# Summing squares on VectorE before the ones-matmul in the norm that follows each FFN

### What is the reference?

```python
def rms_norm(x, g):
    return x * lax.rsqrt(jnp.mean(x * x, axis=-1, keepdims=True) + EPS) * g

# per layer (D_MODEL 1024, D_FF 2816)
x = x + 0.5 * rms_norm(swiglu(rms_norm(x, f1_pre), f1_wg, f1_wu, f1_wd), f1_post)
h = rms_norm(x, m_pre)               # conv / gMLP / Conformer mixer on h
...
x = x + rms_norm(mix, m_post)
x = x + 0.5 * rms_norm(swiglu(rms_norm(x, f2_pre), f2_wg, f2_wu, f2_wd), f2_post)
gate = jax.nn.sigmoid(rms_norm(x, e_pre) @ e_wg)
x = x + rms_norm(gate * (p @ e_wp), e_post)
```

### Which lines change?

In the boundaries after an FFN (`fold=True`; two tiles, two layers, two FFNs, three sub-blocks: 24 of them), the squares of channel blocks 0 to 6 are added up by six additions on VectorE. Five write an fp32 sum in the PSUM bank that the statistic uses; the sixth writes bf16 over the square of block 6. One ones-matmul takes that sum and a second one takes the square of block 7. The boundaries after the mixer and after the last sub-layer keep their eight ones-matmuls.

```diff
--- before.py
+++ after.py
@@ -875,7 +875,7 @@
                    acq=[self.st] if self.c == 0 else (), tag="stat")
                 self.c += 1
 
-        def boundary(si, ys, Y, gains, nxt, g, eps=EPS):
+        def boundary(si, ys, Y, gains, nxt, g, eps=EPS, fold=False):
             c0, n, t0_, npr, nsa = subs[si]
             rstd_inplace(ys.st, n, g, eps)
             st2 = Buf("st") if nxt is not None else None
@@ -885,7 +885,18 @@
                 if nxt is not None:
                     TT_(Xs(si, m), Xs(si, m), bv(t, 0, n), ALU.add, n, (1, g), eng="pool", alt=True, tag="xadd")
                     SQ_(Hs(si, m), Xs(si, m), n, (1, g), tag="xsq")
-                    MM(bv(st2, 0, n), fx(ONESB[:]), Hs(si, m), n, m == 0, m == KC - 1, (0, g), acq=[st2] if m == 0 else (), tag="stat")
+                    A_ = bv(st2, 0, n)
+                    if not fold:
+                        MM(A_, fx(ONESB[:]), Hs(si, m), n, m == 0, m == KC - 1, (0, g), acq=[st2] if m == 0 else (), tag="stat")
+                    elif m == 1:
+                        TT_(A_, Hs(si, 0), Hs(si, 1), ALU.add, n, (1, g), acq=[st2], tag="xsum")
+                    elif 1 < m < KC - 2:
+                        TT_(A_, Hs(si, m), A_, ALU.add, n, (1, g), tag="xsum")
+                    elif m == KC - 2:
+                        TT_(Hs(si, m), Hs(si, m), A_, ALU.add, n, (1, g), tag="xsum")
+                        MM(A_, fx(ONESB[:]), Hs(si, m), n, True, False, (0, g), tag="stat")
+                    elif m == KC - 1:
+                        MM(A_, fx(ONESB[:]), Hs(si, m), n, False, True, (0, g), tag="stat")
                 else:
                     TT_(bv(t, 0, n), Xs(si, m), bv(t, 0, n), ALU.add, n, (1, g), eng="pool", alt=True, tag="xadd")
                     DMA("sp", raw(yv[:, m, tok0 + t0_:tok0 + t0_ + npr]), bv(t, 0, npr), [bv(t, 0, npr)], [], "c_out", 512 * npr, (0, g), tag="y")
@@ -929,7 +940,7 @@
                     o_ = ACT(Ys(si, m), bv(yp, 0, n), AF.Copy, n, (0, g), tag="ycopy")
                     if si == 0 and m == 3:
                         mid[0] = o_
-                boundary(si, ys, Ys, gains_post, nxt, downs[KC - 1].g + skew(si) + 0.5)
+                boundary(si, ys, Ys, gains_post, nxt, downs[KC - 1].g + skew(si) + 0.5, fold=True)
 
         prenorm_first(0, G_F1PRE, g0 - 1)
```

### What does the profiler show before the change?

One profiled execution on the slowest core, in us unless ns is written; L12 is line 12 of the kernel. 1 busy time (PEld: TensorE's weight loads), 2 busy tenths in 40 slices (PEclk: granted clock), 3 DMA queues, 4 the chain that ended last, 5 costly groups with the idle time before them and its releaser, 6 DMA issues.

```text
span 2662.7 us, 52925 instructions; the slowest of 8 cores (2655.2 to 2662.7 us)
## 1 busy us (share of the span) xinstructions
PE 2552.5 (96%) x18352; PEld 1677.8 (63%) x18576; DVE 1132.0 (43%) x2680; ACT 1090.5 (41%) x2220; POOL 613.8 (23%) x943
## 2 busy tenths in 40 slices
PE   6999999999999999999999999999989999999996
PEld 3676565666566666666566765667656676566764
DVE  2222775215621368321662137722174215772237
ACT  3123673125611376322741237722274124761236
POOL 0052232004305223100420412400051222240014
PEclk9999999999999999999999999999999999999998
DMA  8354252434335524233655542533343444334341
GB/s 164 58 94 82 41 96 49 75 66 83 53 76 91 93 43 89 48 70 66 124 124 96 114 89 37 93 64 65 63 80 64 83 70 83 42 72 80 61 83 65
DMA packets 54595, 205.43 MB, mean 77 GB/s; under 512 B 10656, under 2 KB 23744, under 8 KB 39456
## 3 DMA queue, kind: packets, MB, share of 16 engines
q0 software_dynamic: 32608, 178.81, 38.2%
q1 hardware_dynamic: 21728, 23.23, 3.1%
HBM read 372.17 MB, written 9.63 MB: 143 GB/s over the span
## 4 chain that ended last, share of the span: by engine, by line
PE 90%; DVE 3%; ACT 3%; issue 3%; DMA 1%; POOL 1%; DVEq 0%; SPq 0%; ACTq 0%; POOLq 0%
PE PS L614 88%; PE PS L620 2%; ACT L490 1%; DVE XT L656 1%; ACT SCR L645 1%; DVE R L663 0%; ACT SQS L645 0%; DMA RING<-W 0%; DMA XT<-xT 0%; DVE SCR L663 0%; POOL R L651 0%; DVE SCR L656 0%; ACT R L645 0%; ACT PS L645 0%; POOL XT L656 0%
## 5 line engine op out<-in xcount | busy, mean ns | idle before, releaser
L614 PE MATMUL PS<-R,RING 128*128 128x256 bf16 (+2 forms) x10439 | 1602.3, 310 | 52.0 <-ACT SCR L645 23.9
L614 PEld LDWEIGHTS PS<-R,RING 128*128 128x128 bf16 x10560 | 1030.7, 98 | 556.1 <-issue 75.2
L645 ACT ACTIVATE SCR<-PS 128x256 f32<-128x256 f32 (+2 forms) x818 | 372.3, 463 | 965.6 <-PE PS L614 948.9
L614 PE MATMUL PS<-HIDR,RING 128*128 128x256 bf16 (+2 forms) x4934 | 752.8, 309 | 10.0 <-ACT SQS L645 3.5
L656 DVE TENSOR_TENSOR HIDR<-SCR,PS 128x512 bf16<-128x512 f32 (+2 forms) x552 | 282.3, 512 | 873.2 <-PE PS L614 856.5
L614 PEld LDWEIGHTS PS<-HIDR,RING 128*128 128x128 bf16 x4992 | 487.4, 98 | 252.3 <-issue 3.3
L685 POOL DMA_DIRECT2D RING<-W x192 | 106.5, 555 | 1585.7 <-PE PS L614 1526.8
L645 ACT ACTIVATE SQS<-PS 128x256 bf16<-128x256 f32 (+2 forms) x288 | 131.4, 456 | 436.9 <-PE PS L614 432.6
L656 POOL TENSOR_TENSOR XT<-XT,SCR 128x256 f32<-128x256 f32 (+2 forms) x221 | 206.0, 941 | 270.1 <-DVE SCR L663 246.0
L663 DVE SCALAR_TENSOR_TENSOR R<-XT,VECT,PS 128x256 bf16<-128x256 f32 (+2 forms) x368 | 186.0, 564 | 65.7 <-ACT PS L645 53.2
L490 ACT ACT_TABLE_LOAD x163 | 209.1, 1283 | 2.9
(11 more groups left out here) (92 smaller groups left out, 1063.4 us busy)
## 6 DMA issues: line engine op xcount, KB each, us to landing
RING<-W POOLq DMA_DIRECT2D x116, 1024.0 KB, 8.6
RING<-W POOLq DMA_DIRECT2D x64, 704.0 KB, 6.1
RING<-W POOLq DMA_DIRECT2D x8, 768.0 KB, 6.5
XT<-xT SPq DMA_DIRECT2D x8, 512.0 KB, 10.9
XT<-xT SPq DMA_DIRECT2D x16, 256.0 KB, 9.0
yT<-SCR SPq DMA_DIRECT2D x16, 256.0 KB, 3.2
yT<-SCR SPq DMA_DIRECT2D x32, 128.0 KB, 2.2
RING<-W POOLq DMA_DIRECT2D x4, 512.0 KB, 5.1
```

Of the source, the lines that this page charges most:

```text
L614: S.add("pe", lambda e: e.matmul(out.build(), lhsT.build(), rhs.build(), start=start, stop=stop), r=[lhsT, rhs], w=[out], dur=max(n, 64) / ...
L645: return e.activation(out=out.build(), in_=in_.build(), func=func, **k2)
```

### How fast was the old version?

| | |
|---|---|
| median time, 8 cores | 2665.72 us |
| time of the profiled execution | 2664.45 us |
| its span, slowest core | 2662.7 us |
| spans of the cores | 2655.2 to 2662.7 us |
| mean granted TensorE clock of that core | 0.992 |
| TensorE busy | 2552.5 us, 96% |
| VectorE busy | 1132.0 us, 43% |
| ScalarE busy | 1090.5 us, 41% |
| GpSimd busy | 613.8 us, 23% |
| share of TensorE in the chain that ended last | 90% |

### What was expected?

TensorE, busy 96% of the span, was taken to bound the kernel. From 2665.7 us, 20.6 us of removed ones-matmuls came off and 5 us for longer waits went on, giving 2650 us, with 2641 to 2667 us as the range.

### Did it help?

Change in run time: -0.31%.

The change takes 2657.9 us in the median, against 2666.5 us for the kernel before in the same runs: the ratio is 0.9969, 95% interval 0.9959 to 0.9979, so 8.3 us (5.6 to 10.9) came out of the 20.6 us that the removed matmuls were counted at.

A forecast was written before the change was run, and what follows sets the result against it.

The forecast's parts named there:

- the 20.6 us that the removed matmuls were counted at: FFN boundaries: six of eight ones-matmuls go in each of 24, saving 2.6 us per FFN, 20.6 us over eight FFNs.
- The bound: Whole kernel: TensorE bounds it, busy 96% of the span, so most of what leaves its queue should leave the time.
- the price of a removed matmul: TensorE queue: by the starts, 0.21 us for a 512-column ones-matmul and about 0.11 us for a 256-column one.
- 5 us for longer waits: Some of the eight FFN stages: 5 us set against the saving because TensorE would wait longer there.
- down-projection matmuls were still running at 285 us: Sub-block 1, well after h appears: TensorE has work to fill with, so it does not stop for the longer boundary.
- 0.69 us: VectorE in the FFN boundaries: each of the 144 new additions was said to take 0.69 us or less.
- The bound of 99 us for all 144: VectorE, 43% busy: the 144 additions bring at most 99 us, which matters only where VectorE is dense.
- The way to the other side: Sub-block 0's boundary grows 4.1 us, filling work runs out; eight stages wait 33 us against 20.6 us saved, about 2678 us.
- the filling work: TensorE during sub-block 0's boundary: down-projection matmuls of sub-block 1, which were to keep it from stopping.
- The step before it, that VectorE is nearly full in that boundary: Sub-block 0's 13.3 us boundary: VectorE nearly full, so six additions put 4.1 us more there, some given back via GpSimd.

### Why was the prediction right, and where its sum was not?

**The main cause.** The change makes the kernel 8.3 us faster because TensorE bounds it and has 144 ones-matmuls fewer. Those were counted at 20.6 us, and only the half after FFN 1 reached the time: with the change made there alone, the kernel was 10.1 us faster, of 10.3 us counted. After FFN 2 the same change alone made it 3.7 us slower (ratio 1.0014, 1.0003 to 1.0025). There the loss against the counted 10.3 us is 14 us, and in the four stages after FFN 2 TensorE waited 43.8 us on core 0, where it had waited 34.1 us before. The largest piece of the loss that was isolated is VectorE's first addition: it reads two tiles in SBUF and is held up while GpSimd runs. With one of its operands taken from PSUM, and the same order on every engine, 7.7 us came back. The rest is located, in these waits and in a lower clock, but not isolated.

**What was right.** The bound (TensorE, in a queue where the ones-matmuls stood between other matmuls) and the price of a removed matmul: 10.1 us for 72 of them after FFN 1, and 20.5 us for all 144 when the additions after FFN 2 were left out and the PSUM bank in which the statistic is summed was taken late there, at block 6 in place of block 1. The forecast of 2650 us was 7.9 us below the measured 2657.9 us, within its range of 2641 to 2667 us, which is wide enough to hold no change at all.

**The step that failed: 5 us for longer waits.** What did not arrive is 12.3 us (20.6 less 8.3), where 5 us were allowed. The ground given for the small number was that down-projection matmuls were still running at 285 us, well after the next stage had begun. That was read from one boundary after FFN 1, which leads to the mixer, and applied to all eight. After FFN 2 comes the last sub-layer, and in those stages TensorE's idle time rose by 1.7, 2.4 and 4.3 us in three stages of core 0, while the stages with the mixer became shorter by 2.6 to 5.1 us. That the last sub-layer has too little other work for TensorE is my reading of this.

**The additions were priced from the wrong row.** 0.69 us was the time of an addition of 512 columns with one operand in PSUM. Five of the six are of that kind, and cost it or less. The first reads two squares in SBUF. The bound of 99 us for all 144 held (91.7 us), but not the price of each. Rows of VectorE and GpSimd in the kernel after, in a boundary after FFN 2 (core 6; start us, us, engine):

```profile
1947.71 0.72 POOL L656 TENSOR_TENSOR XT<-XT,SCR 128x256 f32<-128x256 f32 x1
...
1947.99 2.30 DVE L656 TENSOR_TENSOR PS<-R 128x256 f32<-128x256 bf16 x1
...
1948.40 1.03 POOL L651 TENSOR_TENSOR SQS<-HIDR 128x512 bf16<-128x512 f32 x1
...
1949.40 0.60 POOL L651 TENSOR_TENSOR R<-XT 128x256 bf16<-128x256 f32 x1
...
1950.21 0.86 DVE L663 SCALAR_TENSOR_TENSOR SCR<-R,VECH,PS 128x256 f32<-128x256 f32 x2
```

The addition of 256 columns took 2.30 us, where 0.42 us is its usual time, and ended only after three GpSimd instructions in a row had ended (1949.40 + 0.60). What stands behind it on VectorE started only at 1950.21. With the PSUM operand, in the kernel that has the change after FFN 2 alone, the same addition took 0.42 us (core 0):

```profile
1947.02 0.73 POOL L656 TENSOR_TENSOR XT<-XT,SCR 128x256 f32<-128x256 f32 x1
...
1947.30 0.42 DVE L656 TENSOR_TENSOR PS<-R,PS 128x256 f32<-128x256 bf16 x1
...
1947.71 1.04 POOL L651 TENSOR_TENSOR SQS<-HIDR 128x512 bf16<-128x512 f32 x1
...
1948.41 1.87 DVE L656 TENSOR_TENSOR XT<-XT,SCR 128x256 f32<-128x256 f32 x1
```

There the next operation with two SBUF operands, a residual addition at 1948.41, was stretched in its place, to 1.87 us; it is one that the kernel before has too. The Trainium skill says of this, in "SBUF — State Buffer", section "SBUF: two separate sides", that VectorE and GpSimd share a pair of ports as an exclusive lock, held for a whole instruction, and that a VectorE operation with two SBUF inputs needs it against a GpSimd operation that reads SBUF. The trace agrees: the addition with one PSUM operand ran 0.42 us, the one with two SBUF operands 2.30 us, both beside GpSimd. After FFN 1 the same first additions were stretched as well, if less (1.10 us in the mean of 12 on core 0, 1.46 us after FFN 2), and there the saving arrived all the same. I read it so that what VectorE loses costs nothing where TensorE has other work.

**What the rest of the loss is, as far as it was tested.** With the first addition on PSUM, the change after FFN 2 saved 4.0 us; with no additions at all and the bank of the statistic held from block 0, 4.3 us. By this pair the additions cost nothing that can be seen once all of them read PSUM, and some 6 us of the 10.3 us are not their doing. Another pair points the other way: with the bank held from block 0, a kernel with additions that read PSUM and that no matmul waits for was 4 us slower than the one without, with intervals that overlap, and this is not explained. When the bank was taken only at block 6, more arrived: 10.9 us without additions, 6.1 us with additions that no matmul waits for, against 0.0 us with such additions and the bank held from block 0 (0.9967 to 0.9987 against 0.9988 to 1.0013).

I read a wait of TensorE for ScalarE's SCR as a wait for a bank to come free, since ScalarE empties banks into SCR and no matmul in these rows reads SCR. Two of them in the kernel after:

```profile
1952.79 1.67 PE L614 MATMUL PS<-R,RING 128*128 128x512 bf16 x7 [1.43 <-ACT SCR L645]
...
1962.79 1.67 PE L614 MATMUL PS<-R,RING 128*128 128x512 bf16 x7 [1.77 <-ACT SCR L645]
```

These waits are the largest group in the four stages after FFN 2, but they did not grow: 24.4 us on core 0 before, and 21.6 us with the change there alone. All waits together grew by 9.7 us (34.1 to 43.8 us). What grew are the waits for squares from ScalarE (SQS, from 4.2 to 7.9 us; R, from 1.4 to 5.9 us) and for h from VectorE (R, from 0.6 to 4.8 us). The main waits of TensorE in the third of these stages, before and with the change after FFN 2 alone (us in total, times, longest):

```profile
PE PS L614 <- ACT SCR L645: 6.9, 4, 2.8
PE PS L614 <- ACT R L645: 0.7, 1, 0.7
```

```profile
PE PS L614 <- ACT R L645: 4.3, 3, 2.0
PE PS L614 <- ACT SCR L645: 3.7, 3, 1.8
PE PS L614 <- DVE R L663: 2.4, 1, 2.4
```

So the saving after FFN 2 was not lost to longer waits for banks: TensorE came to wait for values that ScalarE and VectorE had not made yet. Moving the operand to PSUM brought the 43.8 us down to 38.9 us, and the 4.8 us of waits for h stayed. A late bank may still help: without additions the waits for banks on core 0 were 25.5 us with the bank held from block 0, and 19.7 us with it taken at block 6. That the kernels with the late bank are faster is shown by one pair of runs; that the bank is the reason is not, since they also have another order on the engines. Of the 14 us, what the 9.7 us of waits leave fits the clock: with the change after FFN 2 alone it was 0.50 for 49.6 us (median of the cores), against 37.1 us before, which by an estimate from these two numbers, half of the difference, costs at most 6 us. No run isolates this.

**The way to the other side** that was named, the boundary of sub-block 0 growing by 4.1 us in eight stages until the filling work runs out, did not come: it grew by 1.4 us in the boundary shown, and by 0.1 to 1.6 us in all eight on core 0. The step before it, that VectorE is nearly full in that boundary, was wrong: it was busy for 9.96 of 13.28 us, so a good part of the additions went into its gaps, and one residual addition of the eight went to GpSimd. After FFN 2 TensorE did wait longer, though this boundary grew no more there than after FFN 1.

### What carries over to other kernels?

When work is taken off the bounding engine at several places, price each place by itself: look there whether ready work remains behind what is removed, and which resource (a buffer, a bank) the next operation waits for. A saving read from one boundary arrived at the four places after FFN 1 (10.1 us of 10.3 us) and not at the four after FFN 2 (3.7 us slower). When work is moved to VectorE beside a busy GpSimd, take its price from a row with the same kinds of operands: taking one operand of 12 additions from PSUM in place of SBUF was worth 7.7 us here.

### What did the hardware show that was not expected?

An addition on VectorE with both inputs in SBUF did not wait for one GpSimd instruction, but through a run of them: 2.30 us across three, and the 24 first additions of the change took 1278 ns in the mean, against 509 ns for the 96 that followed them with one input in PSUM (the kernel after, groups on VectorE):

```profile
L656 DVE TENSOR_TENSOR PS<-R,PS 128x256 f32<-128x256 bf16 (+2 forms) x96 | 48.8, 509 | 0.6 <-DVE SCR L663 0.2
L656 DVE TENSOR_TENSOR PS<-R 128x256 f32<-128x256 bf16 (+2 forms) x24 | 30.7, 1278 | 2.4 <-PE PS L614 1.7 <-POOL R L651 0.4
```

A thin stretch of TensorE was followed by half the clock, which costs more than the wait itself. In the third of the four stages after FFN 2, in the kernel after (core 0), TensorE was busy 5.42 of 8 us between 1980 and 1988 us, and in the stretch that followed the granted clock was 0.50, the lower of its two levels; then it was full again (window; its length, PE busy (instructions), PEld, DVE, ACT, POOL; granted clock, DMA share, GB/s):

```profile
1980.00:1988.00 8.00, 5.42 (x46) 4.15 (x43) 5.46 (x13) 6.53 (x12) 6.60 (x8) 1.00 0.42 79
1988.50:1994.50 6.00, 4.81 (x15) 1.75 (x15) 5.78 (x10) 3.99 (x8) 2.93 (x5) 0.50 1.03 209
1996.00:2004.00 8.00, 8.00 (x41) 3.83 (x40) 5.30 (x13) 5.51 (x9) 5.07 (x8) 1.00 0.14 28
```

In the window of that whole stage (1806 to 2127 us) the clock was 0.50 for 10.2 us, against 3.4 us before (core 0, and the median of the cores), and TensorE was busy for 307.55 us with 18 matmuls fewer, against 307.32 us before.
